# Two of the four weight sums of each up pair on GpSimd instead of DVE, in a hybrid encoder step

**Profiler page.** How to read it: one execution, slowest core, us unless ns; L and a number is a source line. 1 busy time by engine, 2 the same in 40 slices (tenths; PEclk the granted TensorE clock), 3 DMA queues, 4 the chain that set the end, 5 groups by cost and what they waited for, 6 DMA issues and landing times.

```text
span 1369.5 us, 29045 instructions
## 1 busy us (share of the span) xinstructions
PE 1330.8 (97%) x12256; PEld 1291.3 (94%) x12256; DVE 968.1 (71%) x1494; ACT 677.6 (49%) x1165; POOL 136.6 (10%) x99
## 2 busy tenths in 40 slices
PE   9999999998999999999999999999989999999997
PEld 8999889898999999999998989888989999999996
DVE  6975766788758567576659667677896675665846
ACT  5333555645617428256334335556564282461743
POOL 0000000021030120210300000000211202102011
PEclk9999999999999999999999999999999999999998
DMA  7133333222322313323221323432223233231221
GB/s 238 58 100 104 98 109 103 79 86 74 112 91 93 124 62 108 95 77 108 93 65 49 101 86 113 119 109 77 79 87 115 65 112 102 78 124 62 93 78 66
DMA packets 56145, 129.80 MB, mean 95 GB/s; under 512 B 11600, under 2 KB 23504, under 8 KB 56016
## 3 DMA queue, kind: packets, MB, share of 16 engines
q1 hardware_dynamic: 55440, 127.42, 29.4%
q10 hardware_dynamic: 576, 0.52, 0.1%
HBM read 118.48 MB, written 7.21 MB: 92 GB/s over the span
## 4 chain that ended last, share of the span: by engine, by line
PE 82%; DVE 11%; ACT 3%; issue 2%; DMA 0%; DVEq 0%; SPq 0%; ACTq 0%
PE PS L1697 80%; PE PS L1946 1%; DVE wlo L1061 1%; ACT Pr L776 1%; ACT whi L579 1%; DVE QK L1199 1%; DVE Pm L1279 1%; PE PS L1827 1%; DVE F L1186 1%; DVE Pr L1382 0%; DVE xlo L990 0%; DVE h L1469 0%; ACT whi L614 0%; DVE gb L1234 0%; DVE ssum L1000 0%
## 5 line engine op out<-in xcount | busy, mean ns | idle before, releaser
L1697 PE MATMUL PS<-xhi,whi 128*128 128x272 f32 x1408 | 343.7, 296 | 3.4 <-DVE wlo L1061 2.4
L1697 PE MATMUL PS<-xlo,whi 128*128 128x272 f32 x1408 | 334.3, 289 | 0.0
L1697 PE MATMUL PS<-xhi,wlo 128*128 128x272 f32 x1408 | 333.5, 289 | 0.0
L1697 PE MATMUL PS<-zhi,whi 128*128 128x272 f32 x1280 | 267.5, 288 | 0.4 <-DVE wlo L1016 0.4
L1697 PE MATMUL PS<-zlo,whi 128*128 128x272 f32 x1280 | 267.1, 288 | 0.0
L1697 PE MATMUL PS<-zhi,wlo 128*128 128x272 f32 x1280 | 266.2, 287 | 0.0
L1697 PEld LDWEIGHTS PS<-xhi,whi 128*128 128x128 f32 x1408 | 238.1, 190 | 15.5 <-issue 7.2
L1697 PEld LDWEIGHTS PS<-xlo,whi 128*128 128x128 f32 x1408 | 238.8, 190 | 0.0
L1697 PEld LDWEIGHTS PS<-xhi,wlo 128*128 128x128 f32 x1408 | 237.9, 190 | 0.0
L1697 PEld LDWEIGHTS PS<-zhi,whi 128*128 128x128 f32 x1280 | 201.4, 188 | 1.0 <-DVE wlo L1016 0.9
L1697 PEld LDWEIGHTS PS<-zlo,whi 128*128 128x128 f32 x1280 | 201.8, 188 | 0.0
(11 more groups left out here) (259 smaller groups left out, 1911.2 us busy)
## 6 DMA issues: line engine op xcount, KB each, us to landing
raw<-in_wu SPq DMA_DIRECT2D x198, 512.0 KB, 3.5
Bh<-in_bias SPq DMA_DIRECT2D x16, 256.0 KB, 4.0
h<-in_x SPq DMA_DIRECT2D x8, 272.0 KB, 5.1
out_k_t<-att_k SPq DMA_DIRECT2D x8, 272.0 KB, 2.2
out_y<-h SPq DMA_DIRECT2D x8, 272.0 KB, 2.3
ckb<-in_ck SPq DMA_DIRECT2D x8, 256.0 KB, 3.5
cvb<-in_cv SPq DMA_DIRECT2D x8, 256.0 KB, 4.9
out_v_p<-vtk SPq DMA_DIRECT2D x8, 256.0 KB, 2.7
```

The source lines that it names most:

```text
L1697: return nc.tensor.matmul(out, lhsT, rhs, start=start, stop=stop, skip_group_check=True)
```

**Timings so far.**

- median of 3 runs: 1373.68 us
- profiled execution: own time, span: 1371.65 us, 1369.5 us
- TensorE matmul busy: 1330.8 us (97%)
- DVE busy: 968.1 us (71%)
- ScalarE busy: 677.6 us (49%)
- GpSimd busy: 136.6 us (10%), 99 instructions

**Computes.**

```python
x = x + concat[A, B, C] @ W_out
x = x + relu(RMSNorm(x) @ W_up)^2 @ W_down        # W_up 1024 x 4096, W_down 4096 x 1024

def channel_mix(h, n2, w_up_l, w_down_l):
    u = rmsnorm(h, n2) @ w_up_l
    return (jnp.square(jax.nn.relu(u)) @ w_down_l).astype(h.dtype)
```

**Modification.** GpSimd makes `s12` left and `b` left of each pair, DVE `s12` right and `s4`. A semaphore `w_pool` counts GpSimd's sums; `w_sum` now counts DVE's two. In GpSimd's program the sums of pair 0 of a layer stand behind the fourth addition of squares, those of pair 1 behind the all-reduce, those of the first pair of later groups behind the fourth residual addition of the group before, and the others ahead of the residual additions of their group.

```diff
# GpSimd
+                    def pair_sums(q):
+                        g, j = divmod(q, PAIRS)
+                        n = raw_no(g, 2 * j)
+                        a, b = raw[n % RAW], raw[(n + 1) % RAW]
+                        left, right = slice(0, HD2), slice(HD2, D)
+                        for i in (n, n + 1):
+                            pool.wait_ge(sems[f"w_in{i % RAW}"], upto(f"w_in{i % RAW}", 16 * (i // RAW + 1)))
+                        if q:
+                            pool.wait_ge(sems["p_lo"], upto("p_lo", 4 * (q - 1) + 2))
+                        nc.gpsimd.tensor_tensor(s12[:, left], b[:, left], b[:, right], ALU.add).then_inc(sems["w_pool"], 1)
+                        pool.wait_ge(sems["w_pool"], upto("w_pool", 2 * q + 1))
+                        nc.gpsimd.tensor_tensor(b[:, left], a[:, left], b[:, left], ALU.subtract).then_inc(sems["w_pool"], 1)
                     for m in range(KC):
                         pool.wait_ge(sems["squared"], upto("squared", KC + m + 1))
...
+                        if m == 3:
+                            pair_sums(0)
                     pool.wait_ge(sems["sq_used"], upto("sq_used", KC))
                     nc.gpsimd.partition_all_reduce(rstd[:, :], ssum[:, :], P, RADD).then_inc(sems["ss_all"], 1)
...
                     for g in range(GROUPS):
+                        for j in range(1, PAIRS):
+                            pair_sums(PAIRS * g + j)
                         for m in range(KC - 2 if final(layer, g) else KC):
                             add_down(m, g)
+                            if m == 3 and g + 1 < GROUPS:
+                                pair_sums(PAIRS * (g + 1))
# ScalarE, pair_split
+                        elif block == "s3":
+                            act.wait_ge(sems["w_pool"], upto("w_pool", 2 * q + 2))
                         else:
-                            act.wait_ge(sems["w_sum"], upto("w_sum", 4 * q + (0, 2, 4, 3)[k]))
+                            act.wait_ge(sems["w_sum"], upto("w_sum", 2 * q + k))
# DVE, pair_sum
-                        if k == 0:
-                            for i in (n, n + 1):
-                                dve.wait_ge(sems[f"w_in{i % RAW}"], upto(f"w_in{i % RAW}", 16 * (i // RAW + 1)))
+                        if k == 1:
+                            dve.wait_ge(sems[f"w_in{n % RAW}"], upto(f"w_in{n % RAW}", 16 * (n // RAW + 1)))
+                            dve.wait_ge(sems["w_pool"], upto("w_pool", 2 * q + 1))
+                            ins = nc.vector.tensor_tensor(s12[:, right], s12[:, left], a[:, left], ALU.subtract)
+                        else:
+                            dve.wait_ge(sems["w_sum"], upto("w_sum", 2 * q + 1))
                             if q:
                                 dve.wait_ge(sems["p_lo"], upto("p_lo", 4 * (q - 1) + 3))
-                            ins = nc.vector.tensor_tensor(s12[:, left], b[:, left], b[:, right], ALU.add)
-                        elif k == 1:
-                            dve.wait_ge(sems["w_sum"], upto("w_sum", 4 * q + 1))
-                            ins = nc.vector.tensor_tensor(s12[:, right], s12[:, left], a[:, left], ALU.subtract)
-                        elif k == 2:
-                            ins = nc.vector.tensor_tensor(b[:, left], a[:, left], b[:, left], ALU.subtract)
-                        else:
-                            dve.wait_ge(sems["w_sum"], upto("w_sum", 4 * q + 2))
                             ins = nc.vector.tensor_tensor(s4[:, :], a[:, right], s12[:, right], ALU.subtract)
# DVE, pair_step(g, j)
-                        if more:
-                            pair_sum(q + 1, 0)
                         if j:
                             z_rest(q - 1, 0)
                         if more:
                             pair_sum(q + 1, 1)
-                            pair_sum(q + 1, 2)
                         pair_rest(q, "s3")
                         if more:
                             pair_sum(q + 1, 3)
```

More of the change, by code:

```diff
@@ L176 @@
     half_f=HK, t1_sum=HK, t1_hi=HK, t1_lo=HK, t_sum=3 * HK, t_hi=HK, t_lo=HK,
-    w_sum=4 * GROUPS * PAIRS, p_hi=4 * GROUPS * PAIRS, p_lo=4 * GROUPS * PAIRS, part_done=7 * GROUPS * PAIRS,
+    w_sum=2 * GROUPS * PAIRS, w_pool=2 * GROUPS * PAIRS, p_hi=4 * GROUPS * PAIRS, p_lo=4 * GROUPS * PAIRS, part_done=7 * GROUPS * PAIRS,
     held=4 * GROUPS * PAIRS, joined=4 * GROUPS * PAIRS, z_hi=GROUPS * KC, z_lo=GROUPS * KC, out_dma=16 * 8, stored=96)
@@ L335, in hybrid_encoder @@
             "gate_act", "gate_dve", "cat_dve", "cat_hi", "cat_lo", "half_f", "t1_sum", "t1_hi", "t1_lo",
-            "t_sum", "t_hi", "t_lo", "w_sum", "p_hi", "p_lo", "part_done", "held", "joined", "z_hi", "z_lo", "out_dma", "stored0", "stored1", "dve_link", "act_link",
+            "t_sum", "t_hi", "t_lo", "w_sum", "w_pool", "p_hi", "p_lo", "part_done", "held", "joined", "z_hi", "z_lo", "out_dma", "stored0", "stored1", "dve_link", "act_link",
         ]
@@ L398, in load @@
                                 sp.wait_ge(sems["p_lo"], upto("p_lo", 4 * (PAIRS * g + k // 2) + (1, 4)[k % 2]))
+                                sp.wait_ge(sems["w_pool"], upto("w_pool", 2 * (PAIRS * g + k // 2) + 2))
                         sp.dma_start(raw[n % RAW][:, :], wu[layer * UNITS + n, :, :]).then_inc(sems[f"w_in{n % RAW}"], 16)
@@ L1523, in _ @@
                         if m == 5:
-                            for k in range(4):
+                            for k in (1, 3):
                                 pair_sum(0, k)
```

**Estimate beforehand.** TensorE was taken to bound the feed-forward stages. A 6.1 us stop plus about 2 us at half clock, less about 1 us swallowed, gave 7.1 us per layer, 14 for two; later groups some 1 us: 1389 us, range 1381 to 1397.

**Outcome.** Slower: a run takes 2.1% more time than it did.

The changed kernel takes 1402.36 us (median of 4 runs, 1399.68 to 1403.5) against 1373.97 us before (median of 4 runs): 28.4 us more, ratio 1.0208 with a 95% interval of [1.0196, 1.0221].

A forecast was written before the change was run, and what follows sets the result against it.

The forecast's parts named there:

- nothing to win in the steady stages: Four up pairs: TensorE busy all 42.2 us at full clock, DVE 34.9 us, so lightening DVE by two sums per pair wins nothing.
- where the end moves: First pair of each layer: GpSimd's sums behind the all-reduce delay DVE's s3 subtraction to near 335.2; TensorE stands some 6.1 us.
- way to the other side: Pair 1: if the all-reduce ends before DVE reaches its sum, nothing waits, 1374 us; chance of within 0.2% was 0.07.
- the step that GpSimd's first sum would end near 332.2: Pair 1, behind the all-reduce ending at 330.83: GpSimd's first sum ends near 332.2, its second near 333.6.
- the half clock behind the stop: After TensorE's stop in each layer's first pair: clock drops to 0.50, costing about 2 us more.
- what the stop would swallow: Behind TensorE's stop in each layer: small waits of about 1 us are swallowed, leaving 7.1 us per layer.
- about 1 us at the start of later groups: Start of each later group: GpSimd's sum behind a residual addition may add a few tenths each, some 1 us in all.
- what GpSimd does to DVE: Feed-forward pairs: GpSimd's sums, about 1.35 us each, slow DVE meanwhile, but the 7 us of slack take that up.

**Why the prediction was wrong.**

The forecast was 1389 us (1381 to 1397), 15 us more than before; the kernel took 1402.4 us, 28.4 us more. The direction and the place were right; the size was about half of what came.

**The main cause.** GpSimd's sums of pair 1 of each layer stand in its program behind the all-reduce. They start only after it has run and after a further gap of 6.6 to 7.2 us in which GpSimd waits for no other engine and no transfer that the profile shows. DVE, which works in the order of its program, waits 13.85 us in layer 0 for the first of them, with the subtraction behind it that TensorE needs for pair 0; TensorE stands still for 11.75 us in layer 0 and 12.8 us in layer 1. With only the two sums of this pair moved to GpSimd, 4 of 64 in the two layers, the kernel took 1400.5 us, 26 of the 28.4 us. With all 64 on GpSimd and an elementwise copy in place of the all-reduce it took 1374.1 us, as before the change. With all 64 on GpSimd and the all-reduce kept, but put behind the sums of the layer's first group, it took 1376.1 us.

**Right: nothing to win in the steady stages.** The prediction held that TensorE is busy at full clock through the up pairs, so that a lighter DVE wins nothing. In the window from 450 to 500 us of the changed kernel TensorE is busy 50.00 of 50.00 us, as before.

**Right: where the end moves.** It named the all-reduce, DVE's sum behind it, block s3 and TensorE's stop. Its way to the other side, that the all-reduce ends before DVE reaches its sum and nothing waits, did not come: DVE waited 13.85 us.

**Wrong: the step that GpSimd's first sum would end near 332.2.** The prediction let the sum start when the all-reduce ends, at about 330.8, and so put the time between the two at nothing, without a reason. The all-reduce ended at 330.61, but the sum ran from 337.25 to 338.5. The kernel before already had a gap of 5.63 us ahead of its all-reduce, and the prediction copied that row without asking what filled the gap, nor whether the way back costs the same. So the s3 subtraction ended at 341.5 instead of the forecast 335.2, and TensorE stood 11.75 us instead of 6.1. The two stops, 11.75 and 12.8 us, are 12.4 us more than twice 6.1; the whole miss is 13.4 us. With one small GpSimd addition set behind the all-reduce in the kernel before, where no one waits for it, the gap was 7.29 us in layer 0 and 8.10 us in layer 1, and the time of its one run 1372.1 us: the gap had been there unseen.

**What the gap is.** At 321.6 us, ahead of the all-reduce, and at 330.6 us, when it ends, the trace of the changed kernel has an instruction MODIFY_POOL_CONFIG in GpSimd's queue, and a gap behind each, of 5.57 and 6.64 us. The Trainium skill (GPSIMD Engine Reference, Instruction dispatch) states that the first call to a freshly loaded GpSimd kernel pays about 6 us more "with no visible profile instruction". The traces agree, with 5.57 us ahead of the all-reduce, and they show the like on the way back, 6.64 us ahead of an ordinary addition. With a copy in place of the all-reduce both gaps and both instructions were gone. That loads of code fill the gaps is inferred from this; the trace has the instruction's start and not the length of a load. The instruction alone does not make a gap: behind a pair of them at 1.7 us of the same trace GpSimd's next work begins within 0.2 us.

**Right: the half clock behind the stop. Wrong: what the stop would swallow.** About 2 us per layer were forecast for the half clock behind TensorE's stop, and 1 us of small waits was taken off again. From 342 to 346 us the granted clock is 0.50, with 10 matmuls in 2 us instead of 18, which costs some 2 us. But the small waits that TensorE has up to 420 us in the kernel before, behind its stop of 3.7 us, are 0.4 us in all. From the start of the all-reduce of layer 0 to GpSimd's clearing of a tile for layer 1 the changed kernel took 13.7 us longer (373.30 against 359.56 us), 2.0 us beside the stop of 11.75 us, where the forecast had 1 us beside its stop.

**Wrong, but small: about 1 us at the start of later groups.** The forecast let GpSimd's sum behind a residual addition hold TensorE up there. It did not come: TensorE waited for split up weights four times only, all at the beginnings of the feed-forward parts of the two layers.

**Missed: the reach of the gap.** With the sums of pair 1 back on DVE the kernel still took 1380.6 us: a gap of 7.15 us then stood ahead of the sums of pair 2, and DVE waited 3.24 us for them. In the changed kernel, with its longer stop at pair 1, TensorE has no wait at pair 2, which is why the two parts, 26 and 6.5 us, are more than the whole of 28.4 us.

**Half right: what GpSimd does to DVE.** The prediction held that GpSimd's sums slow DVE and that DVE's slack takes it up. In the steady stages it did, but the slowing is large: DVE gave away 43.5 us of sums and became 9.6 us less busy. Where the feed-forward part begins, DVE is on the path. With the sums of the first group put ahead of the all-reduce, two DVE instructions there are 1.96 us longer together, TensorE's stop ahead of the next part is 1.96 us longer in each layer, and the kernel is still 3 us slower than before. That the 3 us come from this is read from the trace and not tested.

**What to carry to other kernels.**

Before giving work to a lightly used engine, look at what stands in its program at that spot, and at every idle time there that nothing released: this GpSimd was 90% idle, and yet out of reach for some 16 us (5.6 + 3.4 + 6.6) just when its result was wanted. Put work that others wait for ahead of a rare custom instruction, and that instruction where its result is next needed. A cost can hide in idle time until something stands behind it; one small instruction put there shows it without moving the time. And first ask whether there is anything to win: TensorE was the limit, and no kernel with sums on GpSimd was faster than the kernel before; the best that computes the same took 1376.1 us against 1373.0 us.

**What the runs showed of the hardware.**

- On GpSimd, the way from ordinary instructions to the all-reduce has an idle time of 5.6 to 6.2 us, and the way back one of 6.6 to 8.1 us where work stands right behind it, in both layers of every kernel of this study that has the all-reduce there. Each begins with an instruction MODIFY_POOL_CONFIG of 0.1 us or less. On the way back it comes right when the all-reduce ends, also in the kernel before (330.8 us), whose next GpSimd work began only at 375.9 us.
- DVE instructions that read two tiles in SBUF become two to four times as long beside a GpSimd instruction: 0.44 and 0.49 us became 1.39 and 1.50 us beside two sums, and a sum of 512 columns took 2.88 instead of 0.68 us beside the all-reduce. The Trainium skill (GPSIMD Engine Reference, Key points) says that the two share their SBUF interfaces and contend when DVE has two SBUF inputs; these instructions have at least two, and the traces agree.
- A GpSimd sum of 512 columns takes 1.25 to 1.46 us where little disturbs it, against 0.68 us on DVE. So 43.5 us of DVE work became 94.3 us of GpSimd work (230.9 less 136.6) and freed 9.6 us of DVE.
